# A fourth staging buffer for w_ada, and the head of channel mixing moved into token mixing

**Profiler page.** The page is one execution under the profiler, slowest core; times in us unless marked ns, Lnnn a source line. Parts: engine busy times, 40 slices in busy tenths (PEclk is TensorE's granted clock), DMA queues, the critical chain, the costliest instruction groups (busy, mean ns, idle before and its releaser), DMA issues. The chain is left out here.

```text
span 2536.1 us, 38246 instructions; the slowest of 8 cores (2497.1 to 2536.1 us)
## 1 busy us (share of the span) xinstructions
PE 2032.2 (80%) x11168; PEld 973.2 (38%) x11168; DVE 1747.1 (69%) x2670; ACT 1180.2 (47%) x2291; POOL 422.9 (17%) x771
## 2 busy tenths in 40 slices
PE   0277668889898898888858058989898989898997
PEld 0133334444444344444423023434343434343433
DVE  2076687979989798988953048585858585857683
ACT  0253444656756465665433036363636362535351
POOL 3000221010100100100000023131313131313111
PEclk9988789989999999989879579999999999999998
DMA  9916593333443423433223910111111111111001
GB/s 179 140 34 100 87 176 79 100 130 71 126 108 126 109 88 113 99 116 84 90 67 112 313 52 26 67 34 63 38 56 45 51 51 51 50 42 51 34 34 59
DMA packets 93913, 218.69 MB, mean 86 GB/s; under 512 B 30224, under 2 KB 52880, under 8 KB 92304
## 3 DMA queue, kind: packets, MB, share of 16 engines
q1 hardware_dynamic: 38304, 155.43, 18.3%
q0 software_dynamic: 44720, 43.52, 12.0%
q10 hardware_dynamic: 10688, 17.30, 2.0%
HBM read 219.38 MB, written 57.67 MB: 109 GB/s over the span
## 5 line engine op out<-in xcount | busy, mean ns | idle before, releaser
L1139 PE MATMUL ps_all<-sb_h2T,sb_wup 128*128 128x512 bf16 x2816 | 653.6, 387 | 68.2 <-DVE sb_acc L1227 65.9
L927 DVE SCALAR_TENSOR_TENSOR sb_cacc<-sb_u,sb_dv,sb_cacc 128x512 f32<-128x512 bf16 x960 | 647.4, 745 | 0.1
L1139 PEld LDWEIGHTS ps_all<-sb_h2T,sb_wup 128*128 128x128 bf16 x2816 | 270.3, 99 | 436.6 <-issue 151.8
L1190 ACT ACTIVATE sb_acc<-ps_all,sb_colv 128x512 f32<-128x512 f32 x352 | 273.1, 778 | 328.1 <-PE ps_all L1139 204.0
L1224 DVE SCALAR_TENSOR_TENSOR sb_acc<-ps_all,sb_colv,sb_acc 128x511 f32<-128x511 f32 x352 | 261.6, 743 | 119.1 <-ACT sb_tail L1194 117.3
L1154 PE MATMUL ps_all<-sb_wdn,sb_pr 128*128 128x512 bf16 x1408 | 309.2, 381 | 5.1 <-DVE sb_pr L1234 5.1
L1227 DVE SCALAR_TENSOR_TENSOR sb_acc<-ps_all,sb_colv,sb_acc 128x510 f32<-128x510 f32 x352 | 263.5, 749 | 38.7 <-DVE sb_acc L1224 2.7
L683 PE MATMUL ps_all<-sb_hT,sb_wg 128*128 128x512 bf16 x1024 | 266.7, 409 | 13.0 <-DMA sb_wg<-w_conv_o 11.0
L1078 POOL TENSOR_TENSOR sb_acc<-sb_acc,sb_corr 128x2 f32<-128x2 f32 x352 | 116.8, 335 | 547.1 <-DVE sb_acc L1227 547.1
L641 PE MATMUL ps_all<-sb_Qz,sb_KT 128*128 128x512 bf16 x480 | 143.3, 314 | 79.7 <-ACT sb_PT L808 79.5
L1154 PEld LDWEIGHTS ps_all<-sb_wdn,sb_pr 128*128 128x128 bf16 x1408 | 138.4, 98 | 173.6 <-issue 9.3
(11 more groups left out here) (146 smaller groups left out, 2501.8 us busy)
## 6 DMA issues: line engine op xcount, KB each, us to landing
sb_wg<-wgss SPq DMA_DIRECT2D x56, 768.0 KB, 4.4
sb_xin<-x SPq DMA_DIRECT2D x32, 512.0 KB, 4.4
sb_xres<-x SPq DMA_DIRECT2D x32, 512.0 KB, 4.6
x1s<-sb_xres SPq DMA_DIRECT2D x32, 512.0 KB, 2.9
sb_xpre<-x1s SPq DMA_DIRECT2D x32, 512.0 KB, 3.2
sb_xr<-x1s SPq DMA_DIRECT2D x32, 512.0 KB, 3.3
out<-sb_xr SPq DMA_DIRECT2D x32, 512.0 KB, 2.6
wupb<-w_up POOLq DMA_DIRECT2D x8, 1408.0 KB, 16.1
```

The lines of the kernel that those rows point to most:

```text
L927: dve.scalar_tensor_tensor(out=a, in0=u2[t % 2][:, cc, k:k + T], scalar=wcol, in1=a, op0=ALU.mult, op1=ALU.add).then_inc(s_conv, 1)
L1139: mm = pe.matmul(ubank(g), lhsT=wup[:, dc, cch * 128:(cch + 1) * 128], rhs=h2T[t % 2][:, dc, :], start=(dc == 0), stop=(dc == 7))
L1190: act.activation(out=acc[g % 6][:], in_=ubank(g), func=AF.Identity, scale=colv[:, O_WFF + 88 + cch:O_WFF + 89 + cch], bias=colv[:, O_BFF + ...
```

**Timings so far.**

| what | before |
|---|---|
| median of 3 timed runs | 2540.27 us |
| the profiled execution's own time | 2537.49 us |
| its span, slowest core (core 1) | 2536.1 us |
| PE busy | 2032.2 us (80%) |
| DVE busy | 1747.1 us (69%) |
| ACT busy | 1180.2 us (47%) |
| mean granted clock, core 1 | 0.922 |
| DVE busy tenths, slices 1 to 10 of 40 | 2 0 7 6 6 8 7 9 7 9 |
| PE busy tenths, slices 21 to 25 of 40 | 8 0 5 8 9 |

**Reference program.**

```python
mod = silu(c) @ w_ada + b_ada          # 6 vectors of 1024: shift, scale, gate, twice
h = rms_norm(x, g_pre_mix) * (1 + sc_m) + sh_m
q, k, v, glu_a, glu_b, gate_a, gate_b = split(h @ w_in + b_in)
a = chunked_rel_attention(q, k, v, rel_bias) @ w_attn_o     # band of 9 chunks of 64
u = causal_dwconv(glu_a * sigmoid(glu_b), w_dw, b_dw)       # width 31
cb = silu(layer_norm(u)) @ w_conv_o + b_conv_o
y = (sigmoid(gate_a) * a + sigmoid(gate_b) * cb) @ w_mix_o
x = x + gt_m * rms_norm(y, g_post_mix)                      # token mixing
h = rms_norm(x, g_pre_ffn) * (1 + sc_f) + sh_f
val, gt = split(causal_dwconv(h @ w_up, w_dw, b_dw))        # width 3, w_up is 1024 x 5632
x = x + gt_f * rms_norm((gelu(gt) * val) @ w_down, g_post_ffn)   # channel mixing
```

**Change tried.**

- Setup has a fourth staging buffer for w_ada, which is the second hT buffer. Pieces 0 to 3 are issued ahead of w_in; the GLU columns of w_in come in two halves with a semaphore each; the loads of the bias table and of four constant rows move from the head of SP's queue to behind the first tile's x blocks, and DVE's work on the bias table moves to behind the first tile's GLU.
- Pieces 4 to 11 are each used behind one head of slot 0. Slot 1 has its LayerNorm steps spread as all later slots do, and the load of w_mix_o is issued at the end of slot 0. All of slot 1's transposes but the last stand behind the heads of slot 0.
- wA (the q, k, v and GLU columns of w_in) and hT outlive token mixing. In slot 7, once the last v projection has read wA, SP's queue loads 10 of the 22 column pairs of w_up into it (5.2 MB), and the norm, transposes and modulation of channel mixing's tile 0 run in slot 7 as `pre` and `turn` of a tile 8, into the free hT buffer. The second block loads 12 pairs in three chunks and has no head.

```diff
-UP_CHUNKS = [(0, 2), (2, 4), (4, 8), (8, 15), (15, 22)]
+NUA = 10
+
+UP_CHUNKS = [(10, 12), (12, 16), (16, 22)]
...
-                out += late.get((kind, cc), []) if t > 1 else []
+                out += late.get((kind, cc), [])
...
-    if t == 1:
-        out += [("mod", 0, i) for i in range(8, 12)]
-    if t in (1, NT):
+    if t == NT:
         for key in late:
             out += late[key]
-        out += [("halo", t, 0)] * (t == 1)
-    more = A and t + 1 < NT
+    more = A
...
+        if t == 0:
+            out.append(("mod", 0, 4 + h))
...
-        out.append(("turn", t + 1, 2))
+        out += [("turn", t + 1, q) for q in ((2,) if C else (0, 1, 2))]
...
-    if t == 0:
-        out += [("mod", 0, i) for i in range(4, 8)]
...
-            stage = [yT[:], wmof[:, 0:4096].rearrange("p (d n) -> p d n", d=8), wmof[:, 4096:8192].rearrange("p (d n) -> p d n", d=8)]
+            stage = [yT[:], wmof[:, 0:4096].rearrange("p (d n) -> p d n", d=8), wmof[:, 4096:8192].rearrange("p (d n) -> p d n", d=8), hT2[1][:]]
...
-                        if i >= 3:
-                            pool.wait_ge(s_mod, i - 2)
-                        pool.dma_start(out=stage[i % 3], in_=wada_v[:, :, MODS[i] * 512:(MODS[i] + 1) * 512]).then_inc(d_mod[i % 3], 16)
+                        if i >= 4:
+                            pool.wait_ge(s_mod, i - 3)
+                        pool.dma_start(out=stage[i % 4], in_=wada_v[:, :, MODS[i] * 512:(MODS[i] + 1) * 512]).then_inc(d_mod[i % 4], 16)
...
-                    for i in range(3):
+                    for i in range(4):
...
-                    pool.dma_start(out=wA[:, :, 1536:2560], in_=win_v[:, :, 1536:2560]).then_inc(d_glu, 16)
+                    for half in range(2):
+                        for c0 in (1536 + half * 256, 2048 + half * 256):
+                            pool.dma_start(out=wA[:, :, c0:c0 + 256], in_=win_v[:, :, c0:c0 + 256]).then_inc(d_glu[half], 16)
                     pool.memset(Vr[:].rearrange("p a h d -> p (a h d)"), 1.0).then_inc(s_init, 1)
-                    load_mod(3)
                     pool.dma_start(out=wA[:, :, 0:1536], in_=win_v[:, :, 0:1536]).then_inc(d_qkv, 16)
...
-                                load_mod(4)
-                                load_mod(5)
-                                load_mod(6)
-                            elif 4 <= i <= 8:
-                                load_mod(i + 3)
+                                for k in range(4, 8):
+                                    load_mod(k)
+                            elif 4 <= i < 8:
+                                load_mod(i + 4)
...
-                    sp.dma_start(out=bt32, in_=biasT_d).then_inc(d_bt, 16)
-                    sp.dma_start(out=farb[:], in_=constb_d).then_inc(d_bt, 16)
-                    sp.dma_start(out=GP[:], in_=rowv_d[:, R_BGTM:R_BGTM + 1024]).then_inc(d_rows, 16)
-                    sp.dma_start(out=tg[:].rearrange("p a n -> p (a n)"), in_=rowv_d[:, R_BGTF:R_BGTF + 1024]).then_inc(d_rows, 16)
-                    sp.dma_start(out=xres[0][:], in_=rowv_d[:, R_GPOSTM:R_GPOSTM + 1024]).then_inc(d_rows, 16)
-                    sp.dma_start(out=xres[1][:], in_=rowv_d[:, R_GPOSTF:R_GPOSTF + 1024]).then_inc(d_rows, 16)
...
-                        if kind == "prex" and j + 1 < NB:
+                        if kind == "prex" and j + 1 < NB + 4:
                             sp.wait_ge(s_xn, j + 1)
-                            sp.dma_start(out=xin[:], in_=x_d[(j + 1) * 128:(j + 2) * 128, :]).then_inc(d_x, 16)
+                            src, b = (x_d, j + 1) if j + 1 < NB else (x1_d, j + 1 - NB)
+                            sp.dma_start(out=xin[:], in_=src[b * 128:(b + 1) * 128, :]).then_inc(d_x, 16)
+                        elif kind == "v" and t + 1 == NT and i == 3:
+                            sp.wait_ge(s_vp, 4 * NT)
+                            sp.wait_ge(d_castu, 16 * 8)
+                            for c in range(2):
+                                sp.dma_start(out=wA[:, :, c * NUA * 128:(c + 1) * NUA * 128],
+                                             in_=wupb_d[:, :, (22 - 22 * c) * 128:(22 - 22 * c + NUA) * 128]).then_inc(d_wua, 16)
+                        elif kind == "turn" and t == 0 and i == 0:
+                            sp.dma_start(out=bt32, in_=biasT_d).then_inc(d_bt, 16)
+                            sp.dma_start(out=farb[:], in_=constb_d).then_inc(d_bt, 16)
+                            sp.dma_start(out=GP[:], in_=rowv_d[:, R_BGTM:R_BGTM + 1024]).then_inc(d_rows, 16)
+                            sp.dma_start(out=tg[:].rearrange("p a n -> p (a n)"), in_=rowv_d[:, R_BGTF:R_BGTF + 1024]).then_inc(d_rows, 16)
+                            sp.dma_start(out=xres[0][:], in_=rowv_d[:, R_GPOSTM:R_GPOSTM + 1024]).then_inc(d_rows, 16)
+                            sp.dma_start(out=xres[1][:], in_=rowv_d[:, R_GPOSTF:R_GPOSTF + 1024]).then_inc(d_rows, 16)
...
+                            if kind == "ga" and t == 0 and i % 2 == 0:
+                                pe.wait_ge(d_glu[i // 2], 32)
...
+                            m0, n0 = (0, 0) if t < NT else (8, 24)
                             for dc in range(4):
                                 ins = act.activation(out=hT2[t % 2][:, d0 + dc, p0:p0 + 256], in_=tpv[:, dc * 256:(dc + 1) * 256], func=AF.Identity,
-                                                     scale=modc[:, d0 + dc:d0 + dc + 1], bias=modT[:, d0 + dc:d0 + dc + 1])
+                                                     scale=modc[:, m0 + d0 + dc:m0 + d0 + dc + 1], bias=modT[:, n0 + d0 + dc:n0 + d0 + dc + 1])
...
+                            if n == 3:
+                                dve.wait_ge(d_bt, 32)
+                                for h in range(8):
+                                    dve.tensor_scalar(out=bt32[:, h * 256:(h + 1) * 256], in0=bt32[:, h * 256:(h + 1) * 256], scalar1=farb[:, h:h + 1],
+                                                      scalar2=None, op0=ALU.subtract).then_inc(s_bias, 1)
+                                dve.wait_ge(s_bias, 8)
+                                dve.tensor_copy(out=Bh[:].rearrange("p h q -> p (h q)"), in_=bt32).then_inc(s_bias, 1)
+                                dve.wait_ge(s_bias, 9)
+                                dve.tensor_tensor(out=Bl[:].rearrange("p h q -> p (h q)"), in0=bt32, in1=Bh[:].rearrange("p h q -> p (h q)"),
+                                                  op=ALU.subtract).then_inc(s_bias, 1)
...
-            wup = sb(p2, "wup", [128, 8, 2 * DFF], BF16)
+            wupB = sb(p2, "wup", [128, 8, 2 * (22 - NUA) * 128], BF16)
...
-            h2T = [sb(p2, "h2T%d" % i, [128, 8, T], BF16) for i in range(2)]
+            h2T = hT2
...
-            HEAD = [("pre", 0, 0), ("pre", 0, 1), ("turn", 0, 0), ("turn", 0, 1),
-                    ("pre", 0, 2), ("pre", 0, 3), ("turn", 0, 2), ("turn", 0, 3)]
+            def wup(dc, cch):
+
+                part, c = 1 - cch // 22, cch % 22
+                if c < NUA:
+                    return wA[:, dc, (part * NUA + c) * 128:(part * NUA + c + 1) * 128]
+                return wupB[:, dc, (part * (22 - NUA) + c - NUA) * 128:(part * (22 - NUA) + c - NUA + 1) * 128]
...
-                        for h in (22, 0):
-                            cols = slice((h + c0) * 128, (h + c1) * 128)
-                            act.dma_start(out=wup[:, :, cols], in_=wupb_d[:, :, cols]).then_inc(d_wup[k], 16)
+                        for gate in range(2):
+                            o = (gate * (22 - NUA) + c0 - NUA) * 128
+                            i0 = (22 * (1 - gate) + c0) * 128
+                            act.dma_start(out=wupB[:, :, o:o + (c1 - c0) * 128], in_=wupb_d[:, :, i0:i0 + (c1 - c0) * 128]).then_inc(d_wup[k], 16)
```

More of the change, by code:

```diff
@@ L90, in slot_steps @@
                 if kind == "qk" and i == 0:
-                    out += [("halo", t, 0)] * (t != 1)
-                out += late.get((kind, i), []) if t > 1 else []
+                    out.append(("halo", t, 0))
+                out += late.get((kind, i), [])
     else:
         out.append(("att_t", t - 1, 3))
-    if t == 1:
-        out += [("mod", 0, i) for i in range(8, 12)]
-    if t in (1, NT):
+    if t == NT:
         for key in late:
             out += late[key]
-        out += [("halo", t, 0)] * (t == 1)
-    more = A and t + 1 < NT
+    more = A
     for h in range(8):
@@ L115, in slot_steps @@
                 out.append(("pre" if i == 0 else "prex", t + 1, h - 2))
-            if more and h == 7 and i in (1, 3):
+            if more and C and h == 7 and i in (1, 3):
                 out.append(("turn", t + 1, i // 2))
+        if t == 0:
+            out.append(("mod", 0, 4 + h))
     if C:
@@ L255, in build_nc @@
         mhalf = sb(es, "mhalf", [128, 4], F32)
+        wA = sb(es, "wA", [128, 8, 2560], BF16)
+        hT2 = [sb(es, "hT%d" % i, [128, 8, T], BF16) for i in range(2)]
+        d_wua = sem(es, "d_wua")
         psum = es.enter_context(nc.psum_tensor("ps_all", [128, 4096], F32))
```

(50 more changed lines are left out.)

7 lines of the change are left out of this document (2 added, 5 removed).

**Predicted.** Three stretches, none of them by PE's work, were taken to bound the end: setup, slot 1 and the meeting of the blocks. 20 + 30 + 62 - 8 = 104 us less gave 2436 us, range 2405 to 2468.

**After the run.** Faster: a run takes 4.4% less time than it did.

The kernel after takes 2425.43 us (median of 4 runs, 2420.44 to 2427.97) against 2539.12 us (median of 4 runs of the kernel before beside it). In some executions of any of these kernels one die runs longer at a lower granted clock, and ratios are taken without them: here 0.9556, 95% interval 0.953 to 0.9582. The span of the slowest core, core 1 in both, goes from 2536.1 to 2421.7 us.

A forecast was written before the change was run, and what follows sets the result against it.

The forecast's parts named there:

- Meeting of the blocks: Between the blocks: with no head and six loads, ACT is needed only from about 1428 us; 62 us less.
- 3.1 us an issue: Between the blocks: price per load for the six w_up loads left on ACT, where ten took 31.30 us.
- Setup: Before the first projection: fourth w_ada piece at about 37 us, x chain unchanged, projection near 93 us; 20 us less.
- Slots 0 and 1: Slot 1 at middle-slot density 27 us, plus 8 for late pieces in slot 0, minus 5 for bias work: 30 us.
- the density argument: Slot 1: DVE busy 75% against 90% in a middle slot; reaching the middle slot's density is worth 27 us.
- Slot 7: Work moved into slot 7 (16 us ACT, 4 PE, 5.2 MB ahead of gate weights) comes back in part: 8 us charged.
- The way to the other side: Slot 7, clock and second block: three losses end at about 2546 us; no chance of its own, within 2% overall: 0.05.
- gate weights held back at every head of slot 7: Slot 7, part of the way to the other side: the w_up load delays the gate weights, 40 us.
- a lower clock in denser stretches: Part of the way to the other side: clock of 0.81 to 0.89 in denser stretches takes another 40 us.
- a wait of the second block for its own loads: Second block, part of the way to the other side: it still waits 30 us for its loads.
- three groups of matmuls: Start of the second block: PE already fills three banks before ACT is needed; no separate size given.

**Why the prediction was right, and where it missed.**

The kernel was predicted at 2436 us, 104 us less than before, and measured at 2425.43, 114 us less. The direction and the main cause held; of four terms two were near, one (slots 0 and 1) was three times too large and one charge was not there.

The main cause of the gain is the meeting of the two blocks: the time from the last w_mix_o product to the steady up-projections went from 98.1 to 32.7 us (median of the cores). With the head (norm and transposes of channel mixing's first tile) put back alone, that stretch took 80.0 us and the kernel 2477.27; with the early load of ten pairs of w_up put back alone, it took 48.6 us and the kernel 2442.48. So in this stretch the head is worth 47 us and the early weights 16.

- Meeting of the blocks, predicted 62 us, measured 65. The step was that ACT does nothing before its DMA issues end and that the head stands behind them, so that without the head and with six loads in place of ten the block needs ACT only when these issues end. The run with the head put back shows it: ACT's first instruction came 20 us after its first issue. It shows besides what the prediction did not name, a wait of 16.87 us for one block of x while the weights landed. The price of "3.1 us an issue" was wrong as a price: the issues that are left took 15.29 us for six and 4.47 for two, and with the 5.2 MB ahead of them the same six took 32.36. An issue took longer the larger the loads queued ahead of it were, so ACT was free 19.9 us after its first issue and not after 25.
- Setup, predicted 20 us, measured 23.3. The fourth piece of w_ada was estimated at 37 us and used at 34.48, and the chain of x blocks kept its length. With the constants and bias work put back alone the first projection came 10.2 us later; the other 13 us are the pieces' order with the fourth buffer and the split load of the GLU columns, not taken apart.
- Slots 0 and 1, predicted 30 us, measured 10.2 (292.4 to 282.2 us). This step failed. It took DVE's density, 75% in 160 us of slot 1 against 90% in 120 us out of slot 7, for a sign that only the order kept slot 1 from a middle slot's density, and that the time would shrink in proportion. The 90% leaves out a slot's slow ends: all of slot 2 had 86% in the kernel before (128.05 of 148.82 us), by which slot 1 would lose 19 us and not 27, an estimate. With the order put back alone the two slots took 18.4 us more and setup 4.8 less, so the order is worth 18 us there and 14 in all, and the bias work beside it took 5 back in slot 0. DVE's density in slot 1 did not rise, because something else ended PE's waits there: the first loads of the gate weights. With two thirds of their bytes left out from head 2 on, slot 1 fell from 167.1 to 152.1 us, DVE at 84%. The kernel before had that wait too, 11.0 us of it in slot 1 of core 1, and the density argument stepped over it.
- Slot 7, a charge of 8 us, measured 0 (slots 7 and 8: 246.3 to 245.7 us; 243.5 with the head put back, within the 2 to 4 us by which the cores differ). ACT's 14.6 us of new work went into its idle time, in a stretch in which it is busy for 123.00 of 246.83 us, and the two loads of the 5.2 MB landed in 11.9 and 18.6 us. The load of gate weights behind them took 13.1 us to land, where the median is 4.4, but PE's waits for gate weights were 1.3 us there, against 0.8 before.
- Another 10 us of the gain lie behind the meeting point, 1047.3 us to 1037.7, and were not forecast. With the head put back, which takes away the three groups of matmuls that PE runs before it waits for ACT, this part took 1045.3 us: some 8 of the 10 us go with the head and these groups, which the prediction named and did not price. The last 2 us were not traced.

The errors of the terms, measured gain less forecast, were +3, +3, -20 and +8, and +10 for the stretch behind, which nearly cancel; the rest of the 10 us by which the total is off is the slowest core, which gained more than the median core. That the total missed by less than its worst term is luck.

The way to the other side was gate weights held back at every head of slot 7, a lower clock in denser stretches, and a wait of the second block for its own loads. None of it came: PE waited 1.3 us for gate weights in slot 7, no wait of PE for w_up shows in the second block, and the mean granted clock of core 1 went from 0.922 to 0.945. The rows of before that were taken for a lower clock in denser work say the opposite: 0.81 in the window in which PE was busy for 70%, 0.89 in the one with 78%.

**What to carry to other kernels.**

Where one stage of a kernel ends and the next begins, look at what the first compute instruction of the new stage stands behind in its own engine's queue: here ACT's part of the norm and transposes, 14.6 us of work, stood behind 37 us of DMA issues. Work at such a seam can be cheaper in the stage before, where engines idle: those 14.6 us cost nothing there that shows beyond the differences between cores, and with them put back the seam took 47 us more. Taking the issues off ACT as well gained nothing more, because the next load of x then came while the weights were still landing. And a low density of the bounding engine gives its stretch a price only after each wait in it has a name; one wait that the change does not touch takes the proportional estimate down with it.

**What the runs showed of the hardware.**

How long a DMA issue held its engine depended on what its queue had ahead of it. The issues of w_up's loads of 1024 rows: ten on ACT before, six on ACT after, the same six behind 5.2 MB on ACT, and two on SP in slot 7 (durations in ns: least, median, greatest):

```profile
L1163 ACTq DMA_DIRECT2D sb_wup<-wupb x10: 629/2886/7799, 1403.3 to 1426.8; - x10
```

```profile
L1181 ACTq DMA_DIRECT2D sb_wup<-wupb x6: 627/2497/4886, 1361.6 to 1373.7; - x6
```

```profile
L1178 ACTq DMA_DIRECT2D sb_wup<-wupb x6: 1520/4306/11522, 1359.7 to 1388.1; - x6
```

```profile
L507 SPq DMA_DIRECT2D sb_wA<-wupb x2: 612/678/745, 1147.3 to 1148.0; - x2
```

The first two of such loads on ACT's queue took 0.6 to 0.7 us each, of 0.5 MB or of 2.6 MB. The third took 4.0 us behind two of 0.5 MB (before and after) and 11.52 us behind two of 2.6 MB. Whether what other queues have under way counts as well, these runs do not show. Moving the loads from ACT's queue to SP's moved this wait to SP (14.54 us for the six), and the transfers hardly became faster: from the first issue to the last landing it was 43.4 us on ACT's queue and 41.8 on SP's. The Trainium skill ("DMA: Bandwidth & Descriptors", section "Issuing engines are not separate DMA queues") says that DMAs run on the same 16 DMA engines whoever started them, and that a second issuing engine saves only the time of issuing; the trace agrees on the first by these 43.4 and 41.8 us, and on the second adds that this time was 19.8 us here, not small.

A tiny GpSimd instruction was held for as long as DVE ran its taps without a gap. In slot 0 of core 1 after:

```profile
124.61 23.93 DVE L938 SCALAR_TENSOR_TENSOR sb_cacc<-sb_u,sb_dv,sb_cacc 128x512 f32<-128x512 bf16 x36
...
136.33 12.30 POOL L448 TENSOR_SCALAR sb_msspe<-sb_mssp 128x1 f32<-128x1 f32 x1 [1.01 <-ACT sb_xn L730]
148.46 0.69 DVE L885 TENSOR_TENSOR sb_GP<-ps_all,sb_GP 128x512 f32<-128x512 f32 x1
```

The 128x1 addition, whose least is 0.22 us, took 12.30 us beside 36 taps (instructions of the convolution) with two SBUF inputs each, and ended 0.09 us after the last. It did so on all 8 cores (12.30 to 12.34 us). With the constants and bias work put back it met a run of taps with less of it left and took 6.9 us, on core 1 to 0.08 us after the last. The Trainium skill ("SBUF — State Buffer", section "Who interferes with whom") has a DVE instruction with two SBUF inputs contend with a GpSimd instruction that reads SBUF, and calls the ports they share an exclusive lock. The trace agrees, but here the wait went over some 18 DVE instructions (12.30 us at 0.665 each), not one. It was off the path that sets the end, as far as these traces show, and was not tested by itself.
